# Between the first FFN and the attention: where the first third of the tokens is squared, summed, rooted and scaled

## The edit

In the first FFN the squares of the first third move from the last hidden tile to the one before it, and GpSimd sums them ahead of the last tile's weight sums; this order is used in the second FFN too. The mean, root and reciprocal of the first third stand at the head of the last tile. GpSimd then multiplies the first third by the reciprocal root (`first_third`, 8 products of 128x384), ScalarE applies gain and shift (four blocks inside the last tile, four behind it) and copies the high part, and VectorE only subtracts for the low part (`first_third_lo`). ScalarE loads the table of the root before the last tile as well. In `leave_ffn` the early weight splits, the roots and the reciprocals of thirds 1 and 2 come in another order, and TensorE's sums for their means are placed inside its output and input products.

```diff
 def early_square_slot(k, n):
-    return k.acc[:, third(0)] if n == 0 else chunk(k, 4 + (n - 1) % 4)
+    return k.acc[:, third(0)] if n == 0 else chunk(k, (n - 1) % 4)
...
+def normed_slot(k, n):
...
+    return chunk(k, (7, 8, 9, 10, 11, 6, 4, 5)[n])
...
         self.y_stored = sem("y_stored")
+        self.h3_made = sem("first_third_modulated")
...
                         self.close(last)
-            if early and t == 0:
-                self.mean_square(2)
+                if early and t == 0 and n == 5:
+                    self.mean_square(2)
         self.U.step(2)
...
                 self.y_turns(0, 1)
+            if not to_y and g == 1:
+                self.mean_square(1)
         self.Y.step(4)
         self.GT.step(4)
-        if not to_y:
-            self.mean_square(1)
     def ffn(self, layer):
...
             self.a_out_jobs()
-        self.s_job()
         if layer == 1:
...
             self.mean_square(0)
+        self.s_job()
         self.a_last_out_jobs(layer == 1)
     def up_job(self, at, done=True):
...
         for n in trio:
-            self.third_square(t, n)
+            self.third_square(t, n, late)
     def early_square(self, n):
...
         if n == 0:
-            self.eng.wait_ge(k.gl_made, self.GT.at())
+            self.eng.wait_ge(k.gl_made, self.GT.at(2))
         if n > 4:
...
-    def third_square(self, t, n):
+    def third_square(self, t, n, lo_read=False):
...
             dst = square_slot(k, a)
+            if lo_read and n < DT - 1:
+                self.eng.wait_ge(k.lo3_ready, self.HL + n)
             if self.SU + a >= 6:
...
     def leave_ffn(self, shift):
         k = self.k
+        self.eng.wait_ge(k.wp_lo, self.Y.at())
+        for n in range(7):
+            if n >= 4:
+                self.first_third(shift, n)
+            self.first_third_hi(n)
         self.act(k.pre[:], k.eps[:], ACT.Sqrt)
-        self.third_root(0)
-        self.third_norm(0, shift, 0, 2, k.hhi)
         self.third_squares(1, TRIOS[0], True)
+        self.first_third(shift, 7)
+        self.first_third_hi(7)
+        self.third_squares(1, TRIOS[1], True)
         self.early_split(k.early[0])
-        self.third_norm(0, shift, 2, 4, k.hhi)
-        self.third_squares(1, TRIOS[1])
+        self.third_squares(1, TRIOS[2], True)
         self.early_split(k.early[1])
-        self.third_norm(0, shift, 4, DT, k.hhi)
-        self.third_squares(1, TRIOS[2])
-        for trio in TRIOS:
-            self.third_squares(2, trio)
+        self.third_squares(2, TRIOS[0])
         self.third_root(1)
-        self.third_norm(1, shift, 0, DT, k.hhi)
+        self.third_squares(2, TRIOS[1])
+        self.third_squares(2, TRIOS[2])
+        self.third_norm(1, shift, 0, 4, k.hhi)
         self.third_root(2)
+        self.third_norm(1, shift, 4, DT, k.hhi)
         self.last_third_norm(shift)
...
-    def a_tile(self, parity, kinds, squares=False):
+    def a_tile(self, parity, kinds, squares=False, shift=None):
...
                 self.act(f, f, ACT.Silu).then_inc(k.sg_made, 1)
-            if squares and p < 4:
-                self.early_square(2 * p)
-                self.early_square(2 * p + 1)
+            if squares and 1 <= p < 5:
+                self.early_square(2 * p - 2)
+                self.early_square(2 * p - 1)
+            if shift is not None and p in (4, 5):
+                self.first_third(shift, 2 * p - 8)
+                self.first_third(shift, 2 * p - 7)
         J.step()
...
-    def a_turn(self):
+    def first_third(self, shift, n):
...
+        k, h = self.k, normed_slot(self.k, n)
+        self.eng.wait_ge(k.xg_ready, self.XG + n + 1)
+        for p, q, c in third_parts(0):
+            r = self.act(h[:, p:q], h[:, p:q], ACT.Identity, scale=k.gain[:, n, c:c + 1],
+                         bias=k.mod[:, shift + n, c:c + 1])
+        r.then_inc(k.h3_made, 1)
...
+    def first_third_hi(self, n):
...
+        k = self.k
+        self.eng.wait_ge(k.h3_made, n + 1)
+        self.act(k.hhi[:, n, third(0)], normed_slot(k, n)).then_inc(k.hi3_ready, 1)
...
+    def a_turn(self, squares=False):
...
         self.a_hidden(1)
-        self.a_tile(0, [op_kind(p + 13) for p in range(7)])
+        self.a_tile(0, [op_kind(p + 13) for p in range(7)], squares)
         for half in range(2):
...
-    def a_pass(self):
+    def a_pass(self, shift):
...
         self.GT.step(2)
-        with repeat(a, FT // 2 - 1, (J, 10), (self.Y, OPS_A), (self.YP, 12), (self.YJ, 2), (self.GT, 4),
+        with repeat(a, FT // 2 - 2, (J, 10), (self.Y, OPS_A), (self.YP, 12), (self.YJ, 2), (self.GT, 4),
                     (self.WS, 10), (self.O2, 2), (self.BG2, 2)):
             self.a_turn()
-        self.a_tile(1, [("tile", 1, 6)] + [("out", n // 2, n % 2) for n in range(4)] + [None, None], True)
+        self.a_turn(True)
+        if shift is not None:
+            self.act(k.pre[:], k.eps[:], ACT.Sqrt)
+            self.third_root(0)
+        a.wait_ge(k.sq3_used, self.SU + 7)
+        self.a_tile(1, [("tile", 1, 6)] + [("out", n // 2, n % 2) for n in range(4)] + [None, None],
+                    shift=shift)
         self.a_hidden(1)
...
     def ffn(self, layer):
...
         advance(self, False)
-        self.a_pass()
+        self.a_pass(ADA + SH1 if layer == 0 else None)
         if layer == 0:
...
+    def first_third_lo(self, lo, hi):
...
+        k = self.k
+        for n in range(lo, hi):
+            self.eng.wait_ge(k.hi3_ready, self.HL + n + 1)
+            self.nc.vector.tensor_tensor(k.hlo[:, n, third(0)], normed_slot(k, n), k.hhi[:, n, third(0)],
+                                         ALU.subtract).then_inc(k.lo3_ready, 1)
...
     def leave_ffn(self, gate, shift):
         k = self.k
+        self.first_third_lo(0, 3)
         self.third_out(gate, 1, TRIOS[0])
-        self.third_rstd(0)
-        self.third_lo(0, shift, 0, 3, k.hhi, k.hlo)
+        self.first_third_lo(3, 6)
         self.third_out(gate, 1, TRIOS[1])
+        self.first_third_lo(6, DT)
+        self.third_out(gate, 1, TRIOS[2])
         self.early_split(k.early[0])
-        self.third_lo(0, shift, 3, 5, k.hhi, k.hlo)
-        self.third_out(gate, 1, TRIOS[2])
         self.early_split(k.early[1])
-        self.third_lo(0, shift, 5, DT + 2, k.hhi, k.hlo)
-        for trio in TRIOS:
-            self.third_out(gate, 2, trio)
+        self.third_out(gate, 2, TRIOS[0])
+        self.third_out(gate, 2, TRIOS[1])
         self.third_rstd(1)
-        self.third_lo(1, shift, 0, DT + 2, k.hhi, k.hlo)
+        self.third_out(gate, 2, TRIOS[2])
+        self.third_lo(1, shift, 0, 6, k.hhi, k.hlo)
         self.third_rstd(2)
+        self.third_lo(1, shift, 6, DT + 2, k.hhi, k.hlo)
         self.last_third_lo()
...
-    def a_tile(self, parity, kinds):
+    def a_tile(self, parity, kinds, root=False):
...
             if p == 1:
+                if root:
+                    self.third_rstd(0)
                 dve.wait_ge(k.m5_read, n.at(1))
...
-    def a_pass(self, gate):
+    def a_pass(self, gate, leave):
...
             self.a_turn(gate)
-        self.a_tile(1, [("tile", 1, 6)] + [("out", n // 2, n % 2) for n in range(4)] + [None, None])
+        if leave:
+            self.gains(1, V_N1, SC1)
+        self.a_tile(1, [("tile", 1, 6)] + [("out", n // 2, n % 2) for n in range(4)] + [None, None], leave)
         self.a_hidden(1)
     def y_sums(self):
...
         self.b_pass(gate)
-        self.a_pass(gate)
+        self.a_pass(gate, layer == 0)
         if layer == 0:
-            self.gains(1, V_N1, SC1)
             self.leave_ffn(gate, ADA + SH1)
...
+    def first_third(self):
...
+        k, g = self.k, self.eng
+        g.wait_ge(k.wp_lo, self.Y.at())
+        g.wait_ge(k.gl_made, 2 * FT - 2)
+        g.wait_ge(k.rc3_ready, self.RC + 1)
+        for n in range(DT):
+            g.tensor_tensor(normed_slot(k, n), k.x[:, n, third(0)], k.rstd[:, third(0)], ALU.mult
+                            ).then_inc(k.xg_ready, 1)
...
     def last_third(self):
...
             Y.step(4)
+        self.early_sums()
         self.weight_sums(1, TILE_OPS + 4)
+        if layer == 0:
+            self.first_third()
         Y.step(4)
-        self.early_sums()
     def queries(self, h):
```

## The program it belongs to

```python
def _rms_norm(x, g):
    y = x * lax.rsqrt(jnp.mean(x * x, axis=-1, keepdims=True) + EPS)
    return y * g
def _modulate(h, shift, scale):
    return h * (1 + scale) + shift
...
h = _modulate(_rms_norm(xs, norm2_g[i]), sh2, sc2)
g, u = jnp.split(h @ w_in, 2, axis=-1)
xs = xs + g2 * ((jax.nn.silu(g) * u) @ w_out)
...
h = _modulate(_rms_norm(xs, norm1_g[i]), sh1, sc1)   # next layer: attention's q and kv products
```

## Baseline

| | before |
|---|---|
| median of 3 runs | 3305.33 us |
| profiled execution, own time | 3301.22 us |
| its span | 3299.4 us |
| TensorE (PE) busy | 3112.8 us, 94% |
| VectorE (DVE) busy | 2308.0 us, 70% |
| ScalarE (ACT) busy | 1267.6 us, 38% |
| GpSimd (POOL) busy | 577.6 us, 18% |
| mean granted TensorE clock | 0.976 of full speed |
| share of the chain that ended last | PE 70%, DVE 15%, issue 6%, ACT 4%, DMA 3% |

### One profiled run, no edit

The page is one execution under the profiler, slowest core; times in us unless marked ns, Lnnn a source line. Parts: engine busy times, 40 slices in busy tenths (PEclk is TensorE's granted clock), DMA queues, the critical chain, the costliest instruction groups (busy, mean ns, idle before and its releaser), DMA issues.

```text
span 3299.4 us, 51825 instructions
## 1 busy us (share of the span) xinstructions
PE 3112.8 (94%) x18145; PEld 3010.1 (91%) x18145; DVE 2308.0 (70%) x3938; ACT 1267.6 (38%) x2148; POOL 577.6 (18%) x509
## 2 busy tenths in 40 slices
PE   7999999998999999999899899999988999999997
PEld 4999999997999999999889789989878998999996
DVE  8765887888766677777755576666677667776774
ACT  4433111213443333333442474564754333333334
POOL 3100000002410223232320100000043003332232
PEclk8999999999999999999999999999999999999998
DMA  6344333331333322212113210100013342212221
GB/s 225 125 157 141 117 114 108 116 103 39 109 114 121 109 64 76 70 57 67 54 27 102 77 43 22 34 28 28 14 52 103 121 125 90 76 53 71 67 64 64
DMA packets 377559, 276.03 MB, mean 84 GB/s; under 512 B 19374, under 2 KB 338140, under 8 KB 377452
## 3 DMA queue, kind: packets, MB, share of 16 engines
q1 hardware_dynamic: 366508, 232.73, 23.0%
q0 software_dynamic: 10944, 41.85, 3.7%
HBM read 253.12 MB, written 21.40 MB: 83 GB/s over the span
## 4 chain that ended last, share of the span: by engine, by line
PE 70%; DVE 15%; issue 6%; ACT 4%; DMA 3%; SPq 1%; DVEq 0%; POOL 0%; ACTq 0%; POOLq 0%
PE set L757 19%; PE set L1113 10%; PE set L1114 10%; PE set L1115 10%; PE set L1230 10%; PE set L1392 3%; PE set L1404 3%; DVE pa L2853 2%; PE turned L972 2%; DMA oraw<-in_f_w_out 2%; DVE x L2454 1%; DVE sw L2642 1%; DVE tmp L2477 1%; DVE soft L3279 1%; ACT pr L1536 1%
## 5 line engine op out<-in xcount | busy, mean ns | idle before, releaser
L3393 POOL TENSOR_TENSOR wsum<-graw 128x512 f32<-128x512 f32 x220 | 307.8, 1400 | 1022.2 <-DVE sw L2642 657.4
L1113 PE MATMUL set<-hs,sw 128*128 128x384 f32 x1232 | 413.4, 336 | 8.1 <-DVE sw L2642 4.3
L1536 ACT ACTIVATE whi<-wraw 128x512 fp32r<-128x512 f32 (+1 forms) x331 | 231.0, 714 | 486.0 <-PE set L1115 256.9
L1114 PE MATMUL set<-hs,sw 128*128 128x384 f32 x1232 | 412.9, 335 | 0.0
L1115 PE MATMUL set<-hs,sw 128*128 128x384 f32 x1232 | 412.7, 335 | 0.0
L1230 PE MATMUL set<-gah,sw 128*128 128x384 f32 x1280 | 288.3, 341 | 8.2 <-DVE tmp L2672 8.2
L2555 DVE TENSOR_TENSOR wlo<-wraw,whi 128x512 fp32r<-128x512 f32 x256 | 199.0, 795 | 126.9 <-ACT whi L1536 124.3
L1113 PE MATMUL set<-h0h,whi 128*128 128x384 f32 x672 | 232.3, 346 | 25.4 <-DVE x L2594 25.4
L1536 ACT ACTIVATE tmp<-set 128x384 f32<-128x384 f32 (+1 forms) x171 | 108.8, 636 | 363.0 <-PE set L757 252.5
L2696 DVE SCALAR_TENSOR_TENSOR x<-set,mod,x 128x768 f32<-128x768 f32 x160 | 162.5, 1016 | 117.0 <-PE set L1230 117.0
L1230 PEld LDWEIGHTS set<-gah,sw 128*128 128x128 f32 x1280 | 227.1, 188 | 18.1 <-DVE tmp L2672 13.9
(11 more groups left out here) (292 smaller groups left out, 7340.5 us busy)
## 6 DMA issues: line engine op xcount, KB each, us to landing
wraw<-in_f_w_in SPq DMA_DIRECT2D x176, 256.0 KB, 3.0
graw<-in_f_w_in SPq DMA_DIRECT2D x176, 256.0 KB, 3.6
adu<-in_ada_w SPq DMA_DIRECT2D x48, 512.0 KB, 6.1
wraw<-in_f_w_out SPq DMA_DIRECT2D x88, 256.0 KB, 2.9
oraw<-in_f_w_out SPq DMA_DIRECT2D x88, 256.0 KB, 3.1
wraw<-in_a_w_in SPq DMA_DIRECT2D x64, 256.0 KB, 3.0
v_scratch<-vst POOLq DMA_DIRECT2D x16, 576.0 KB, 3.0
vld<-v_scratch POOLq DMA_DIRECT2D x16, 576.0 KB, 4.3
```

The lines of the kernel that those rows point to most:

```text
L1113: mm(out, wh, mh, start=start, stop=False, skip_group_check=onto)
L1114: mm(out, wh, ml, start=False, stop=False, skip_group_check=onto)
L1536: return self.nc.scalar.activation(out, in_, func, **kw)
L3393: g.tensor_tensor(k.wsum[:, (parity + j) % 2, :], a, b, op).then_inc(k.ws_made, 1)
```

## Measured

Change in run time: +0.23%.

The changed kernel took 3313.54 us (median of 20 runs, 3304.84 to 3321.12) beside 3305.07 us before (20 runs, 3300.64 to 3316.55): a ratio of 1.0023 with a 95% interval of 1.0017 to 1.0030. It is slower by about 8 us. The profiled execution took 3312.24 us, with a span of 3310.7 us and a mean granted clock of 0.975.

The account below looks back on a forecast made before the run. VectorE was taken to bound the boundary, with TensorE waiting. The sum 11.3 + 1.1 - 2 - 2 - 1, some 7 to 11 us with the order of thirds 1 and 2, was taken as 10 us: 3295.5 us, range 3288 to 3303 us.

Parts of the forecast that it names:

- The gain at the boundary: Behind the first FFN's last outputs: most of TensorE's 11.3 us of waits for VectorE's additions to x should go.
- the crowded last tile: Last hidden tile: the 2.54 us reciprocal, two more table loads and ScalarE's four scalings cost TensorE about 2 us.
- 11.3 + 1.1 - 2 - 2: Boundary waits for additions and GpSimd's first-third sums, less 2 us new waits at output groups and 2 us last tile.
- late weight sums: Last tile: GpSimd's seven sums of squares stand before its weight sums; following outputs hide most, 1 us counted.
- the sums of squares ahead of the weight sums: GpSimd in the last tile: seven sums at 1.24 us delay weight sums begun at 1576.14 us; 1 us lost.
- in the second FFN gain and loss nearly cancel: Second FFN, same new order: gain and loss nearly cancel, so it gets no term in the sum.
- The rival named in the prediction: Late weight sums and crowded tile stall TensorE 8 us at each FFN's end, VectorE still limits: about 3312 us; slower 0.07.

## Looking back

### Why the prediction failed

The main cause: GpSimd's seven sums of squares were put ahead of the last hidden tile's weight sums, in both FFNs; the two tiles there took 6.9 us longer in the first FFN and 6.6 us longer in the second. With only two of the weight sums moved back in front of the squares' sums, in both FFNs, these tiles took 6.0 and 5.7 us less and the kernel 3299.36 us in place of 3311.66 us, 12.3 us less. The second cause is 8 us in the attention; 6.9 us of them come from where VectorE's loop over the heads stands in its program. Together they outweigh the 8.8 us that the boundary gained.

- **The gain at the boundary: right in kind, in size partly by luck.** The prediction had VectorE as the limit behind the last outputs, 11.3 us of TensorE's waits for additions to x, and, with the crowded last tile taken off, 8.4 us to win there (11.3 + 1.1 - 2 - 2). The stretch from the end of the last regular outputs to the attention's products fell from 82.74 to 73.92 us, by 8.8 us, and the waits for additions from 11.3 to 1.5 us, 0.9 us of it at the output groups. But other terms missed and made up for each other: the last tile cost more than forecast (next point), 1.8 us of waiting for GpSimd's sums of the second third came where 1.1 us for the first third's went, and two gains stood in no term: waits for low parts fell from 4.3 to 2.3 us, and TensorE's products took 63.06 us in place of 65.62 us. With 1 us taken off for late weight sums the terms add up to 7.4 us; the forecast took 10 us.
- **The crowded last tile: right in kind, mis-sized.** Root, table loads, reciprocal and four scalings were to cost TensorE about 2 us. It waited 5.0 us there, 0.4 us before, and ran the next products at 0.32 us each until about 1636.5 us, at a granted clock of 0.50. The way there was not in the sum: table load, root and reciprocal held up VectorE, which reads the weights that lie where the next ones are to land, so their load was issued 2.9 us later and ScalarE waited 5.32 us for it in place of 3.08 us. The four scalings don't lie on this way. It is read from the waits; no run tried it.
- **The step that failed first: the sums of squares ahead of the weight sums, "the outputs that follow hide most of it, I count 1 us".** They were priced by when the weights are needed, and that is indeed late. But ScalarE takes the split of such a weight sum in its place in the program, ahead of its activation of the tile in hand, and VectorE takes the low part ahead of the tile's last sum. So a weight that nobody needed yet held up a PSUM set that TensorE needed at once: ScalarE stood 4.46 us, TensorE 4.6 us, and then its next products ran at the lower clock (0.87 granted, as a mean, over the following 17 us). The delay itself was larger than the seven sums, too: the first weight sum came at 1590.59 us instead of 1576.14 us, since GpSimd also had to wait for ScalarE's squares. Measured: 6.9 us where 1 us was forecast.
- **The step that failed with it: "in the second FFN gain and loss nearly cancel".** There is no gain there: that FFN is followed by the final norm, where nothing was taken from VectorE; its last stretch went from 70.29 to 70.24 us. The loss came whole, 6.6 us; with only this FFN in its old order the stretch was 61.27 us again in place of 67.89 us. The rival named in the prediction, late weight sums and the crowded tile stalling TensorE at each FFN's end, had this part of the mechanism right. That its 3312 us lies so near the measured 3313.54 us is luck: it had VectorE stay the limit, which is wrong, and it did not know of the attention, and these two are of one size, 8.8 and 8.15 us.
- **What was not in the sum at all: the attention.** The attention's code is the same, yet it takes 8.15 us longer (784.46 to 792.61 us; second profiles 784.38 and 792.59 us). VectorE stops for 2.6 us at both jumps back in the loop over the heads. TensorE, which waits for the split probabilities, is without work for 4.6 us more and its products take 3.6 us more. With 24 idle instructions that put the loop back in its old place, the stretch took 785.74 us, the stops were gone, and the whole kernel was 1.2 us from before. The Trainium skill states, on its page "Runtime: NRT & Kernel Launch", section "Instruction fetch mechanics", that a taken branch to a target outside the engine's instruction window makes execution wait for a fetch. The trace agrees so far as it shows: the stop lies at the jump, and the second instruction queue moved 37 packets before, 48 with the change and 38 with the loop put back. Whether the loop's head lay outside that window, no run shows.

The stretches add up to more (12.8 us between the two profiles) than the medians show (7.4 to 8.5 us). The two profiled executions of before took 3301.22 and 3299.44 us, 4 to 5 us below the medians of before (3305.07 and 3304.30 us), those of the changed kernel 3312.24 and 3313.25 us, near its medians; executions of one kernel scatter by up to 20 us. What scatters was not looked into, and a part of that difference stays open. What sets the 2.6 us, and which places of the loop are bad, stays open too: only two places were seen, 24 instructions apart.

No run has both repairs, two weight sums in front and the loop in its old place. An estimate from the two, 3299.36 less 6.9 us, is 3292.5 us, some 12 us below before in the same series (3304.30 us); by it the idea at the boundary was sound and its price lay elsewhere, but it was not measured.

### What to carry to other kernels

Work that is moved to an engine with much idle time delays what stands behind it in that engine's program, and the engines that consume that: price it by the next in-order instruction that waits for it, not by when the data are needed. Where a shared routine runs in two places, count the gain in each place; a reordering that pays at one can be a pure loss at the other. And compare stretches that the change doesn't touch, since a few instructions more or less ahead of a loop can move a jump's cost in it.

### What the runs showed of the hardware

- VectorE's jump back in a loop of 310 instructions cost nothing visible when 1230 instructions stood before the loop, and 2.6 us a time when 1206 did; 24 idle instructions in between undid it.
- A gap costs more than itself: after 4.63 us without work, TensorE's pairs of 128x384 products took 0.84 us in place of 0.51 us until about 1599 us. The granted clock from 1594.60 to 1599.17 us was 0.51, the lower of its two levels (1.2 GHz, where the upper is 2.4 GHz). With the 2.3 us that all products of the stretch took longer, the wait of 4.6 us became a loss of 6.9 us.
- Seven sums of 128x384 on GpSimd took 8.1 us of work but 11.6 us from first to last (1579.03 to 1590.63 us), because their inputs came between another engine's instructions: GpSimd stood 0.65 and 2.84 us for ScalarE's squares.
- A reciprocal of 2.55 us on VectorE, with a table load and a root on ScalarE ahead of it, made a load of weights start 2.9 us later, since VectorE still had to read the weights that lay in its place.
